# DMA engine outermost in the two weight tensors of an eight-core trunk kernel

## The chip, the cores and the metric

The kernel runs as one program on all eight cores of one Trainium2 chip (die 0 holds cores 0 to 3, die 1 cores 4 to 7). The cores don't talk to each other: each computes 64 of the 512 output tokens and reads every weight of the model for itself. The metric is device microseconds of the slowest core, the median of the timed runs. Lower is better.

## The reference, cut to what matters

Two layers of an encoder trunk on `x` (1, 512, 1024) in float32. Each layer runs three sub-layers, every one with its own RMS norm, a shift, a scale and a gate that come from a conditioning vector `c`:

```python
cond = jax.nn.silu(c)
for l in range(DEPTH):                                   # 2
    mod = (cond @ ada_w[l] + ada_b[l]).reshape(b, 9, 1, D_MODEL)
    sh1, sc1, g1, sh2, sc2, g2, sh3, sc3, g3 = ...       # the nine rows of mod
    h = modulate(rmsnorm(x, ffn1_norm[l]), sh1, sc1)
    x = x + 0.5 * g1 * swiglu(h, ffn1_wi[l], ffn1_wo[l])
    h = modulate(rmsnorm(x, mix_norm[l]), sh2, sc2)
    x = x + g2 * hybrid_mixer(h, ...)                    # attention, pooling, two convolutions,
                                                         # four sigmoid gates, one output projection
    h = modulate(rmsnorm(x, ffn2_norm[l]), sh3, sc3)
    x = x + 0.5 * g3 * swiglu(h, ffn2_wi[l], ffn2_wo[l])
return x
```

The inner width of a feed-forward (`swiglu`) is 2816. The weights are float32: 215 MiB of matmul weights and 72 MiB of `ada_w`, which only ever multiplies the one vector `cond`. That every core reads all of it is what makes the traffic.

## The kernel before, in words

**Layout on the host.** `_lay_out` cuts all matmul weights into tiles of 128 x 128 in the order of use, 16 tiles (`BLOCK`) to a block, 215 blocks (`BLOCKS`). The tensor `stream` holds them with the partition outermost: [128 partitions][215 blocks][16 tiles][128 columns]. So a block is 128 rows of 8 KB, one for each partition, 1720 KiB apart. `ada` holds `ada_w` the same way: [128][72 pairs of steps][2][1024], rows of 8 KB, 576 KiB apart.

**Ring.** In SBUF there are 13 slots (`SLOTS`) of 1 MiB. A slot takes a block of `stream` (then called `ring`, and `ring_lo` after VectorE has written the low parts over it) or a pair of `ada` steps (`ada_buf`). `load_order` (L187) sorts the 215 blocks and the 72 pairs by when they are used up, and `slot_plan` (L198) gives load n the slot n % 13.

**Queue.** One engine, SP, issues all 287 loads in that order from one loop (L530 to L546): it waits until the load that had the slot before has been used up (`mod_cols` for `ada`, `blocks_used` for blocks), then issues `dma_start`. The last block goes in two halves, the first 8 tiles and the last 8 (the last column block of the output projection). ScalarE's queue issues five small loads at the start (`c`, `x`, `masks`, `positions`, `small`). A load's completion adds 16 to the semaphore of its slot.

**Users.** TensorE multiplies straight from the ring (`weigh`, L583; `halves`, L603, in the last stage, where only 64 tokens are left) or, in two of the feed-forwards, from a high part that ScalarE copies out (`w_hi`, L1034) and a low part that VectorE leaves in the slot (`ring_lo`, L1358; products L693 to L695). VectorE uses the `ada` pairs (L1313), one pass of 1024 columns a step.

**What sets the order around the change.** The order of loads, the slots and the waits are fixed by hand before the program runs. The change touches the two tensors' layout in `_lay_out`, and the expressions by which SP's loop addresses them, two new helpers `block_rows` and `ada_rows`.

Of the kernel before, what the change touches and what calls it, by code (L numbers as in the profile page):

```python
# [34 lines left out]
P = 128  # L35
LAYERS = 2
SEQ = 512
D = 1024
DK = D // P
# [55 lines left out]

BLOCK = 16
SLOTS = 13
FFN_TILES = 2 * FK * DK + FK * DK
PROJ_TILES = 30 * DK
BRANCHES = ("sc", "conv", "pool", "attn")  # L100
# [3 lines left out]
BRANCH_TILES = sum(DK * (DK + n) for n in OWN_TILES.values())  # L104
LAYER_TILES = 2 * FFN_TILES + PROJ_TILES + BRANCH_TILES + DK * DK
BLOCKS = LAYERS * LAYER_TILES // BLOCK
# [5 lines left out]
ADA_BLOCK = 2  # L112
# [25 lines left out]
def ada_schedule():  # L138

    counts, order = {}, []  # L140

    def spread(kind, l, places, steps, at_once=1):
        for n in range(places):
            order.append((kind, l, n))
            counts[kind, l, n] = at_once * ((n + 1) * (steps // at_once) // places - n * (steps // at_once) // places)

    spread("start", 0, 2, ADA_FIRST)
    spread("units", 0, FK, 48)
    spread("out", 0, DK, 16)
    spread("conv", 0, 4, 4)  # L150
    spread("proj", 0, PROJ_PLACES, 14)
    spread("branch", 0, 4 * DK, 20)
    spread("ffn1", 0, FFN_HALVES, 6, at_once=ADA_BLOCK)
    spread("proj", 1, PROJ_PLACES, 8)
    spread("tail", 1, TAIL_PLACES, 12)
    assert sum(counts.values()) == ADA_STEPS
    steps, i = {}, 0
    for p in order:
        steps[p] = range(i, i + counts[p])
        i += counts[p]  # L160
    return steps


ADA_AT = ada_schedule()
FFN_START = (LAYER_TILES - FFN_TILES, LAYER_TILES)
HI_EARLY = 3
# [11 lines left out]
def used_up(place):  # L178
# [8 lines left out]
    if kind == "branch":  # L187
        return l * LAYER_TILES + FFN_TILES + PROJ_TILES + n * BRANCH_TILES // (4 * DK) + 24
    if kind == "ffn1":
        return (l + 1) * LAYER_TILES - FFN_TILES + n * HALF_BLOCK + 24  # L190
    if kind == "ffn0":
# [4 lines left out]
def load_order():  # L196

    at = [used_up(place) for place, steps in ADA_AT.items() for _ in steps]  # L198
    loads = [(float(b + 1), "weights", b) for b in range(BLOCKS)]
    for j in range(ADA_STEPS // ADA_BLOCK):  # L200
        done = MIXER_PAIRS[j] if j in MIXER_PAIRS else at[j * ADA_BLOCK + ADA_BLOCK - 1] / BLOCK
        loads.append((done, "ada", j))
    return [load[1:] for load in sorted(loads, key=lambda load: load[0])]


def slot_plan():

    loads = load_order()
    plan = [(kind, i, n % SLOTS, loads[n - SLOTS] if n >= SLOTS else None) for n, (kind, i) in enumerate(loads)]
    return plan, {(kind, i): (slot, n // SLOTS + 1) for n, (kind, i, slot, _) in enumerate(plan)}  # L210

# [15 lines left out]
def trunk_program(nc, io):  # L227
    ctx = ExitStack()
    with ctx:
        place = [(nc.sbuf_base + 31) // 32 * 32]  # L230

        def sb(name, shape, dt=F32):
            at = place[0]
            place[0] += (4 * int(np.prod(shape[1:])) + 31) // 32 * 32
            return nc.alloc_sbuf_tensor_at(name, shape, dt, offset=at)


        ring_at = place[0]
        ring = [sb(f"ring{s}", [P, BLOCK, P]) for s in range(SLOTS)]
        place[0] = ring_at  # L240
        ring_lo = [sb(f"ring_lo{s}", [P, BLOCK, P], F32R) for s in range(SLOTS)]
        place[0] = ring_at
        ada_buf = [sb(f"ada_buf{s}", [P, ADA_BLOCK, D]) for s in range(SLOTS)]
        x = sb("x", [P, DK, T])
# [83 lines left out]
        def sig(name, per_layer=1):  # L328
            return Signal(nc, ctx, name, per_layer)
# [4 lines left out]
        end_loaded = sig("end_loaded")  # L334
        slot_loaded = [sig(f"slot_loaded{s}") for s in range(SLOTS)]

# [175 lines left out]
        use((l, "y", 1), end_scaled, 0, 1)  # L512
        use((l, "act_turn", len(ROUNDS) - 1), act_copied, 0, len(ROUNDS) - 1)
        bank_of = {key: ps[n % 8] for n, (key, _, _) in enumerate(uses)}

        def par_col(l, name, i=0):
# [8 lines left out]

        block = ctx.enter_context(nc.Block())

        @block.sync
        def _(sp):
            sp.dma_start(mats[:], io["mats"]).then_inc(cond_loaded.sem, 16)  # L530
            for kind, i, slot, before in PLAN:
                if before is not None:
                    was, n = before
                    if was == "ada":
                        sp.wait_ge(mod_cols.sem, ADA_BLOCK * (n + 1))
                    else:
                        sp.wait_ge(blocks_used.sem, n + 1)
                if kind == "ada":
                    sp.dma_start(ada_buf[slot][:], io["ada"][:, i]).then_inc(slot_loaded[slot].sem, 16)
                elif i == BLOCKS - 1:  # L540
                    sp.dma_start(ring[slot][:, 0:BLOCK - DK, :],
                                 io["stream"][:, i][:, 0:BLOCK - DK, :]).then_inc(slot_loaded[slot].sem, 16)
                    sp.dma_start(ring[slot][:, BLOCK - DK:, :], io["stream"][:, i][:, BLOCK - DK:, :]).then_inc(
                        end_loaded.sem, 16)
                else:
                    sp.dma_start(ring[slot][:], io["stream"][:, i]).then_inc(slot_loaded[slot].sem, 16)  # L546
            for c in range(2):
                cols = slice(256 * c, 256 * c + 256)
                sp.wait_ge(end_added.sem, c + 1)
                sp.dma_start(io["out"][:, cols], end_x[:, cols]).then_inc(out_stored.sem, 16)  # L550
            sp.wait_ge(out_stored.sem, 32)

        @block.tensor
        def _(pe):
# [114 lines left out]
            def split_ffn(l, f):  # L669
# [14 lines left out]
                def used(half):  # L684
                    after_this(hi_used)
                    if (start + half * HALF_BLOCK) % BLOCK:
                        after_this(blocks_used)
# [55 lines left out]
                for kk in range(FK - LATE):  # L743
                    if kk == 4:
                        turn_act(len(SPLIT_ROUNDS) - 1)
                    for r, (first, _) in enumerate(SPLIT_ROUNDS):
                        if kk == first:
                            pe.wait_ge(act_lo_ready.sem, act_lo_ready(n, 2 * r + 1))
                    for c in range(2):
                        second(kk, c)  # L750
                    used(UP_HALVES + kk)
# [4 lines left out]
                for kk in late:  # L756
                    used(UP_HALVES + kk)
                tile[0] += FFN_TILES
                for c in range(2):
# [188 lines left out]
            def tail_ffn(l):  # L948
# [25 lines left out]
                for r, (_, width) in enumerate(ROUNDS):  # L974
                    for side in ("tail_gate", "tail_up"):
                        out = claim((l, side, r))
                        for kk in range(DK):
                            if (r, side) == (0, "tail_gate"):
                                pe.wait_ge(h_ready.sem, h_ready(l, DK + kk))
                            halves(out[:, 0:width * P], h[:, kk, OUT[l]:], width, kk == 0, kk == DK - 1,  # L980
                                   tail_ffn_done if kk == DK - 1 else None)
                        if r and side == "tail_gate":
                            turn_act(r - 1)
                    if r == 1:
                        by_token()
# [795 lines left out]
def _lay_out(inputs):  # L1781
    f = {name: np.asarray(a) for name, a in inputs.items()}
# [6 lines left out]
    stream = []  # L1789
# [27 lines left out]
    for l in range(LAYERS):  # L1817
# [50 lines left out]
        def cols(a):  # L1868
# [11 lines left out]
    i = np.arange(P)  # L1880
# [2 lines left out]
    turn[low + HD // 2, low] = -1.0  # L1883
    turn[low, low + HD // 2] = 1.0
    shared = {
        "stream": np.stack(stream).reshape(BLOCKS, BLOCK, P, P).transpose(2, 0, 1, 3),
        "ada": f["ada_w"].transpose(0, 2, 1).reshape(-1, ADA_BLOCK, P, D).transpose(2, 0, 1, 3),
        "c": f["c"].reshape(1, D),
        "small": np.concatenate([
            f["ada_b"].reshape(-1, P).T, *par,  # L1890
# [1 line left out]
        "mats": np.stack([np.ones((P, P), np.float32), (i[:, None] // HD == i // HD).astype(np.float32), turn,  # L1892
                          np.eye(P, dtype=np.float32)], axis=1),
    }
    shared = {name: np.ascontiguousarray(a) for name, a in shared.items()}
    before = T - CHUNK
    xs = np.concatenate([np.zeros((before, D), f["x"].dtype), f["x"].reshape(SEQ, D)])
# [32 lines left out]
```

## Time and profile before

| | |
|---|---|
| median of the timed runs | 924.83 us (924.45 to 926.61, 3 runs) |
| profiled execution | 918.29 us, span 916.5 us on the slowest core |
| TensorE / VectorE / ScalarE busy | 797.0 / 537.4 / 267.2 us (87 / 59 / 29%) |
| read from HBM | 302.39 MB per core, 330 GB/s over the span |
| SP's queue, share of 16 DMA engines | 96.6% |

The span runs from the first to the last instruction of a core; the execution's own time is 1.8 us longer. Busy times of engines overlap and don't add up to the span. A DMA share near 1 says that all 16 DMA engines always had a packet under way, not that they moved it at full speed.

### The profile page before, as it was taken

How to read it: one execution, taken by the hardware profiler on the slowest of the kernel's cores; microseconds unless marked ns; L12 is line 12 of the kernel's file. 1: busy time of each engine (PE TensorE's matmuls, PEld its weight loads, DVE VectorE, ACT ScalarE, POOL GpSimd, SP SyncE). 2: the span in 40 equal slices, each digit the busy share in tenths (PEclk: the TensorE clock that was granted, in tenths of full speed). 3: DMA queues.
4: the chain of work that ended last, by engine and by line, in shares of the span. 5: the costliest groups of instructions: out<-in, count | busy, mean ns of one | idle time of the engine just before them, and what ended most of it. 6: DMA issues, size and time to landing. Idle time of an engine off the chain costs nothing.

```text
span 916.5 us, 11495 instructions; the slowest of 8 cores (909.3 to 916.5 us)
## 1 busy us (share of the span) xinstructions
PE 797.0 (87%) x4595; PEld 650.6 (71%) x4595; DVE 537.4 (59%) x1117; ACT 267.2 (29%) x435; POOL 0.2 (0%) x4
## 2 busy tenths in 40 slices
PE   4099998799899879999899997999989985788886
PEld 2099988799899769999778776787889921232331
DVE  1946654524499966453588698998769862410000
ACT  1121100000201034112487575977631040030100
POOL 0000000000000000000000000000000000000000
PEclk9599999999999988888788899999989998868888
DMA  9999999999999999999999999999988899999997
GB/s 276 345 343 330 337 342 340 334 336 346 343 331 336 344 341 332 330 345 343 334 330 347 339 336 325 341 343 345 333 287 296 284 343 345 347 324 340 345 345 240
DMA packets 42392, 303.40 MB, mean 331 GB/s; under 512 B 4706, under 2 KB 5090, under 8 KB 5732
## 3 DMA queue, kind: packets, MB, share of 16 engines
q1 hardware_dynamic: 41904, 301.48, 96.6%
q10 hardware_dynamic: 436, 1.19, 0.4%
q8 instruction: 36, 0.59, 0.2%
q14 instruction: 16, 0.13, 0.0%
HBM read 302.39 MB, written 0.26 MB: 330 GB/s over the span
## 4 chain that ended last, share of the span: by engine, by line
PE 53%; DMA 26%; DVE 16%; ACT 3%; issue 2%; ACTq 0%; DVEq 0%; SPq 0%
PE bank L583 31%; DMA ring<-stream_in 24%; PE bank L693 6%; PE bank L695 6%; PE bank L694 6%; DVE ada_buf L1313 6%; DMA small<-small_in 2%; DVE conv_out L1536 2%; DVE odd_taps L1536 2%; DVE ring_lo L1358 2%; PE bank L603 1%; ACT w_hi L1034 1%; PE bank L628 1%; PE bank L724 0%; DVE rms L1324 0%
## 5 line engine op out<-in xcount | busy, mean ns | idle before, releaser
L583 PE MATMUL bank<-h,ring 128*128 128x128 f32 (+2 forms) x2176 | 315.6, 308 | 40.5 <-ACT h L1052 31.4
L583 PEld LDWEIGHTS bank<-h,ring 128*128 128x128 f32 x2176 | 308.0, 201 | 49.8 <-ACT h L1052 28.9
L1313 DVE SCALAR_TENSOR_TENSOR ada_buf<-ada_buf,cond 128x1024 f32<-128x1024 f32 x144 | 171.0, 1218 | 6.8 <-DMA ada_buf<-ada_in 6.8
L1358 DVE TENSOR_TENSOR ring_lo<-ring,w_hi 128x1024 fp32r<-128x1024 f32 x132 | 155.7, 1220 | 21.8 <-ACT w_hi L1034 21.1
L1034 ACT ACTIVATE w_hi<-ring 128x1024 fp32r<-128x1024 f32 x132 | 136.7, 1062 | 45.8 <-PE bank L693 41.9
L603 PE MATMUL bank<-ring,h 128*64 128x512 f32 (+2 forms) x384 | 83.8, 583 | 24.5 <-DMA ring<-stream_in 22.5
L693 PE MATMUL bank<-w_hi,h_hi 128*128 128x512 f32 x192 | 77.9, 406 | 12.0 <-DVE h_lo L1347 6.5
L603 PEld LDWEIGHTS bank<-ring,h 128*64 128x64 f32 x384 | 28.4, 153 | 74.4 <-issue 36.1
L695 PE MATMUL bank<-ring_lo,h_hi 128*128 128x512 f32 x192 | 76.6, 399 | 0.0
L694 PE MATMUL bank<-w_hi,h_lo 128*128 128x512 f32 x192 | 76.1, 396 | 0.0
L583 PE MATMUL bank<-first_act,ring 128*128 128x192 f32 x352 | 59.8, 334 | 4.2 <-DMA ring<-stream_in 4.2
L583 PEld LDWEIGHTS bank<-first_act,ring 128*128 128x128 f32 x352 | 59.5, 196 | 4.4 <-issue 4.4
L693 PEld LDWEIGHTS bank<-w_hi,h_hi 128*128 128x128 f32 x192 | 39.6, 206 | 21.2 <-issue 9.7
L1387 DVE SCALAR_TENSOR_TENSOR x<-bank,mod_gate,x 128x128 f32<-128x128 f32 (+2 forms) x40 | 12.1, 346 | 65.7 <-PE bank L583 52.7
L694 PEld LDWEIGHTS bank<-w_hi,h_lo 128*128 128x128 f32 x192 | 39.8, 207 | 7.2
L695 PEld LDWEIGHTS bank<-ring_lo,h_hi 128*128 128x128 f32 x192 | 39.4, 205 | 7.4
L1407 DVE TENSOR_TENSOR first_act<-silu,bank 128x192 f32<-128x192 f32 x22 | 7.8, 354 | 56.0 <-ACT silu L1075 56.0
L1075 ACT ACTIVATE silu<-bank 128x192 f32<-128x192 f32 x22 | 7.3, 331 | 113.2 <-PE bank L583 113.2
L1203 ACT ACTIVATE gate_sig<-bank,small 128x128 f32<-128x128 f32 x32 | 11.7, 367 | 89.1 <-PE bank L583 89.0
L1536 DVE SCALAR_TENSOR_TENSOR conv_out<-z,small,conv_out 128x128 f32<-128x128 f32 (+1 forms) x120 | 37.2, 310 | 0.0
L1493 DVE TENSOR_TENSOR tail_act<-tail_act,bank 128x512 f32<-128x512 f32 (+2 forms) x4 | 2.1, 520 | 57.6 <-PE bank L603 57.6
L1024 ACT ACTIVATE square<-x 128x128 f32<-128x128 f32 (+2 forms) x48 | 12.8, 313 | 79.0 <-DVE x L1387 75.8
(192 smaller groups left out, 719.9 us busy)
## 6 DMA issues: line engine op xcount, KB each, us to landing
ring<-stream_in SPq DMA_DIRECT2D x214, 1024.0 KB, 23.0
ada_buf<-ada_in SPq DMA_DIRECT2D x72, 1024.0 KB, 26.3
ring<-stream_in SPq DMA_DIRECT2D x2, 512.0 KB, 32.0
x<-x_in ACTq DMA_DIRECT2D x1, 768.0 KB, 10.8
small<-small_in ACTq DMA_DIRECT2D x1, 290.5 KB, 17.5
mats<-mats_in SPq DMA_DIRECT2D x1, 256.0 KB
out_x<-end_x SPq DMA_DIRECT2D x2, 128.0 KB, 1.8
angle_i<-positions_in ACTq DMA_DIRECT2D x1, 96.0 KB, 13.5
```

What stands on the lines that cost most here:

```text
L583: mm = nc.tensor.matmul(out, ring[slot_at(b)][:, i, :], rhs, start=start, stop=stop)
L603: mm = nc.tensor.matmul(out[CHUNK * j:CHUNK * j + CHUNK, :], tokens, ring[slot_at(b)][:, i:i + width, :].rearrange("p i m -> p (i m)"), st ...
L693: release(nc.tensor.matmul(result, a1, w1, start=first, stop=False))
L694: release(nc.tensor.matmul(result, a2, w1, start=False, stop=False))
L695: return nc.tensor.matmul(result, a1, w2, start=False, stop=last)
L1024: S.activation(square[:, m, t0:], x[:, m, t0:], ACT.Square).then_inc(square_ready.sem, 1)
L1034: S.activation(w_hi[g % HI_BUFS][:], ring[slot_at(b)][:, i:i + HALF_BLOCK, :], ACT.Copy).then_inc(hi_done.sem, 1)
L1203: S.activation(gate_sig[i % 2][:], bank_of[l, BRANCHES[b], m][:, 0:N], ACT.Sigmoid, bias=par_col(l, "b_gate", which * DK + m)).then_inc(si ...
L1313: V.scalar_tensor_tensor(w, w, 1.0, cond[:], ALU.mult, ALU.mult, accum_out=mods[:, i:i + 1]).then_inc(mod_cols.sem, 1)
L1358: V.tensor_tensor(ring_lo[slot_at(b)][:, i:i + HALF_BLOCK, :], ring[slot_at(b)][:, i:i + HALF_BLOCK, :], w_hi[g % HI_BUFS][:].bitcast(F32) ...
L1387: V.scalar_tensor_tensor(x[:, m, t0:], y, mod_gate[:, g, m:m + 1], x[:, m, t0:], ALU.mult, ALU.add).then_inc(x_updated.sem, 1)
L1536: ins = V.scalar_tensor_tensor(sums[t % 2], src, w, sums[t % 2], ALU.mult, ALU.add)
```

## The change

In the source tensors the partition dimension is split in 16 lanes of 8 partitions, and the lane becomes the outermost dimension, ahead of the block: `stream` is [16 lanes][215 blocks][8 partitions][16 tiles][128], `ada` is [16][72][8][2][1024]. Lane e holds partitions 8e to 8e + 7. A load's 128 rows of 8 KB now lie in 16 runs of 64 KB, and in each lane the run of the next block stands right behind. The bytes, the loads, their order, their slots, the waits and where each row lands are the same.

```diff
+LANES = 16
...
+        def block_rows(i):
+            return io["stream"][:, i]
+
+        def ada_rows(i):
+            return io["ada"][:, i]
...
                 if kind == "ada":
-                    sp.dma_start(ada_buf[slot][:], io["ada"][:, i]).then_inc(slot_loaded[slot].sem, 16)
+                    sp.dma_start(ada_buf[slot][:], ada_rows(i)).then_inc(slot_loaded[slot].sem, 16)
                 elif i == BLOCKS - 1:
                     sp.dma_start(ring[slot][:, 0:BLOCK - DK, :],
-                                 io["stream"][:, i][:, 0:BLOCK - DK, :]).then_inc(slot_loaded[slot].sem, 16)
-                    sp.dma_start(ring[slot][:, BLOCK - DK:, :], io["stream"][:, i][:, BLOCK - DK:, :]).then_inc(
-                        end_loaded.sem, 16)
+                                 block_rows(i)[:, :, 0:BLOCK - DK, :]).then_inc(slot_loaded[slot].sem, 16)
+                    sp.dma_start(ring[slot][:, BLOCK - DK:, :],
+                                 block_rows(i)[:, :, BLOCK - DK:, :]).then_inc(end_loaded.sem, 16)
                 else:
-                    sp.dma_start(ring[slot][:], io["stream"][:, i]).then_inc(slot_loaded[slot].sem, 16)
+                    sp.dma_start(ring[slot][:], block_rows(i)).then_inc(slot_loaded[slot].sem, 16)
...
-        "stream": np.stack(stream).reshape(BLOCKS, BLOCK, P, P).transpose(2, 0, 1, 3),
-        "ada": f["ada_w"].transpose(0, 2, 1).reshape(-1, ADA_BLOCK, P, D).transpose(2, 0, 1, 3),
+        "stream": np.stack(stream).reshape(BLOCKS, BLOCK, P, P).transpose(0, 2, 1, 3),
+        "ada": f["ada_w"].transpose(0, 2, 1).reshape(-1, ADA_BLOCK, P, D).transpose(0, 2, 1, 3),
...
+    shared["stream"] = shared["stream"].reshape(BLOCKS, LANES, P // LANES, BLOCK, P).transpose(1, 0, 2, 3, 4)
+    shared["ada"] = shared["ada"].reshape(-1, LANES, P // LANES, ADA_BLOCK, D).transpose(1, 0, 2, 3, 4)
```

## Rows read from the trace of the kernel before

**Rows 1.** Spans and granted clock of the cores: the shortest and the longest.

```profile
core: us from the first to the last instruction, mean granted TensorE clock
core 2: 909.3 us, clock 0.924
...
core 6: 916.5 us, clock 0.894
```

**Rows 2.** Page: the span in 40 slices, DMA share in tenths and rate.

```profile
DMA  9999999999999999999999999999988899999997
GB/s 276 345 343 330 337 342 340 334 336 346 343 331 336 344 341 332 330 345 343 334 330 347 339 336 325 341 343 345 333 287 296 284 343 345 347 324 340 345 345 240
DMA packets 42392, 303.40 MB, mean 331 GB/s; under 512 B 4706, under 2 KB 5090, under 8 KB 5732
```

**Rows 3.** Page, DMA queues: packets, MB, share of 16 engines' span.

```profile
q1 hardware_dynamic: 41904, 301.48, 96.6%
```

**Rows 4.** Page, DMA issues: count, KB each, median us from issue to landing.

```profile
ring<-stream_in SPq DMA_DIRECT2D x214, 1024.0 KB, 23.0
ada_buf<-ada_in SPq DMA_DIRECT2D x72, 1024.0 KB, 26.3
ring<-stream_in SPq DMA_DIRECT2D x2, 512.0 KB, 32.0
```

**Rows 5.** Windows by stage, core 6: busy us, granted clock, DMA share, GB/s.

```profile
20.00:40.00 20.00, 0.00 (x0) 0.00 (x0) 19.43 (x42) 3.24 (x6) 0.00 (x0) 0.50 1.00 344
46.00:114.00 68.00, 67.09 (x388) 62.81 (x389) 39.16 (x78) 10.19 (x24) 0.00 (x0) 0.97 0.99 336
...
665.00:740.00 75.00, 71.33 (x570) 64.41 (x570) 63.40 (x219) 14.31 (x33) 0.00 (x0) 0.95 0.89 294
740.00:806.00 66.00, 46.73 (x184) 14.40 (x182) 24.77 (x58) 12.81 (x26) 0.00 (x0) 0.84 0.99 346
806.00:908.00 102.00, 84.21 (x399) 31.99 (x395) 7.36 (x25) 11.79 (x30) 0.00 (x0) 0.79 0.99 336
```

**Rows 6.** Chain of waits in order of time: start us, us, what.

```profile
114.39 32.68 DMA ring<-stream_in
...
147.80 33.67 DMA ring<-stream_in
181.61 59.79 PE bank L583 x352
...
740.34 55.21 DMA ring<-stream_in x2
...
873.67 34.51 DMA ring<-stream_in
908.22 4.46 PE bank L603 x16
```

**Rows 7.** Waits for `ring`, 740 to 917 us, then 20 to 240 us.

```profile
PEld bank L603 <- DMA ring<-stream_in: 51.0, 28, 7.6
...
PE bank L583 <- DMA ring<-stream_in: 9.4, 8, 4.2
```

**Rows 8.** Timeline of the tail: the first matmuls of two loads that follow each other.

```profile
898.07 2.33 PE L603 MATMUL bank<-ring,act_in 128*64 128x512 f32 x8 [0.75 <-DMA ring<-stream_in]
...
901.18 2.33 PE L603 MATMUL bank<-ring,act_in 128*64 128x512 f32 x8 [0.78 <-DMA ring<-stream_in]
```

**Rows 9.** DMA view, 40 slices: of 665 to 735 us, then 740 to 908 us.

```profile
GB/s 295 314 314 346 351 328 318 159 384 155 295 286 192 393 215 403 197 398 206 407 215 370 154 412 89 370 178 239 370 248 346 192 337 304 281 286 295 300 332 346
...
GB/s 330 345 355 339 349 341 349 351 337 347 355 347 343 341 353 347 330 296 312 332 330 306 349 353 349 347 353 337 337 351 347 330 367 332 349 353 343 339 308 311
```

**Rows 10.** SP's issues at L546: duration in ns, least, median, most.

```profile
L546 SPq DMA_DIRECT2D ring<-stream_in x214: 327/328/6751, 5.6 to 873.7; - x107
```

**Rows 11.** Page: busy us and instructions of the engines.

```profile
PE 797.0 (87%) x4595; PEld 650.6 (71%) x4595; DVE 537.4 (59%) x1117; ACT 267.2 (29%) x435; POOL 0.2 (0%) x4
```

## The prediction, made before the changed kernel was run

> **What bounds the kernel now.** I read the cores first, then the page's slices and queues, then the windows by stage, the chain, the waits, and last the DMA view of two short stretches. All eight cores end within 7.2 us of each other [rows 1], so no single core is the case; I follow core 6. The DMA digit is 9 in all slices but four, 29 to 31 among them, and the rate stays near 340 GB/s [rows 2]. One queue moves 301.48 of the 303.40 MB and keeps its engines busy for 96.6% of the span [rows 3], by 214 whole loads of `ring`, 72 of `ada_buf` and two halves, 287 MiB in all [rows 4]. The windows give 336 to 346 GB/s at a share of 0.99 or 1.00 from 46 to 665 and again from 740 to 908 us. Only 665 to 740 has idle DMA engines (0.89, 294 GB/s): there every slot is full and the compute is the slower side [rows 5]. The chain of waits agrees: loads at 114 to 181 us and from 740 us to the end, engines in between [rows 6]. In the tail TensorE's weight loads wait 51.0 us for `ring` over 28 waits, before 240 us its matmuls 9.4 us [rows 7]. So 235 us (114 to 181, 740 to 908) are bound by transfers outright; between them compute binds, with transfers only about 8 us (0.11 of 75) from binding too. A faster stream wins little, a slower one soon costs its full length.
>
> How fast is one engine? In the tail a load is consumed every 3.11 us (898.07 to 901.18) [rows 8]. Each of 16 engines moves eight rows of 8 KB for it, so a row takes 3110/8 = 389 ns; from the mean of 340 GB/s over 740 to 908 us it is 16 x 8192/340 = 385 ns. In the stretch with idle gaps, where few loads are in flight, slices of 1.75 us reach 403, 407 and 412 GB/s [rows 9]: a row then takes 16 x 8192/412 = 318 ns. That is the free rate. The 67 ns between 318 and 385 is what crowding costs today.
>
> **What the change removes, adds and moves.** No instruction of TensorE, VectorE or ScalarE is touched, no wait, no slot and no order in the queue: nothing is added there and I cost that at zero. The number of issues (288) and the bytes stay. The rows of a load stay 8 KB, since each lands in one partition, so I expect as many packets (42392) and no gain per packet. SP spends 327 to 328 ns on an issue, against 3.1 us between loads [rows 10]; a source pattern with one dimension more could even double that and stay hidden behind transfers already queued, some 7 loads deep (median landing 23.0 us at 3.1 us each, [rows 4]). That leaves two things which do change.
>
> First, where an engine reads. Today its eight rows of a load lie 1720 KiB apart in `stream` and 576 KiB apart in `ada`; after, 64 KB in one run. The steps between engines remain 64 KB times 215 and times 72, as now. No trace here shows what a longer run is worth. From above it should not beat by much the best sustained slices of the tail: 355 GB/s (one has 367) against 340 [rows 9]. From below, the weakest slices there have 296 GB/s. I take 340, as most rows do: zero, with +-3%.
>
> Second, which partitions an engine writes. The new source has an outermost dimension of 16, the target one of 128. If sixteen engines share it, engine e can only get lane e, and the host code puts partitions 8e to 8e+7 in it. The old source has 128 on both sides and could be dealt out in any grouping. If today's grouping gives each engine a way of its own into SBUF and eight neighbours straddle two ways, then two engines use each way, four rows at one and four at the other. Two engines that meet share it; each row then takes 2 x 318 = 636 ns. Two that run half a load apart never meet and pay nothing. Nothing restores the good offset: all start the first load together, and an engine ahead of its partner by some rows stays ahead by them. No row of this trace shows the grouping or the sharing, so the price is bounded by the nearest rows: 318 ns a row (never met; in practice today's 385) to 636 ns (always met), or 340 down to 206 GB/s.
>
> The rule that speaks against this change is in the Trainium skill, page SBUF — State Buffer, section Door 1: the DMA port swizzle. It says that partitions p and p+32 share one of 16 ports, four neighbours each, and that a port carries about 27.2 GB/s; page DMA: Bandwidth & Descriptors, section The descriptor swizzle, says that a transfer of 128 partitions is dealt out so that each engine has one port. By that, lanes e and e+4 would share two ports, and in step sixteen engines would move 218 GB/s, an estimate of 303.4/0.218 = 1392 us for the transfers. No row here shows a port; the free rate of 412 GB/s is at least no higher than that page's 435 for all sixteen.
>
> **The sum.** An offset drawn at random makes four of eight rows meet. A load lands only when its slowest engine is done, there are eight pairs, and loads begin in step; I take five of eight: 318 x (1 + 5/8) = 517 ns a row, 4.14 us a load, 254 GB/s. 287 loads x 4.136 = 1187 us. The other 1.92 MB at 254 GB/s: 7.5 us. The first issue at about 1.2 us; after the last landing 916.5 - 908.2 = 8.3 us of matmuls, sum and store [rows 6]. Span 1204 us. At 254 GB/s the stream is below the pace of every window, the weakest of which is 294 GB/s [rows 5], so it binds throughout and the 13 slots hide nothing. The profiled execution took 918.29 us at a span of 916.5, so +1.8; the median of the timed runs, 924.83, lies another 6.5 above. Forecast: 1212 us. With three of eight rows met it is 437 ns, 287 x 3.50 + 6.5 + 9.5 + 8.3 = 1028 us; with all eight, 287 x 5.09 + 9 + 9.5 + 8.3 = 1488 us.
>
> TensorE would have 797 us of work in that [rows 11], 2.8 us per 4.14 us. It idles more, and its granted clock is 0.50 (1.2 of 2.4 GHz) while it idles at 20 to 40 us but 0.79 in the tail, where it already waits for every load [rows 5]. I add nothing for it; at 0.50 throughout, the work would be about 797 x 0.9/0.5 = 1430 us and could itself bind.
>
> **Rivals.**
> Nothing happens. The grouping doesn't matter or an engine's way in isn't shared, and runs of 64 KB read as 8 KB do. For: the crowding of today is between many streams, whatever their order. Then 925 us, within 0.3% (2.8 us), which is about what a measurement of this kernel can tell.
> Longer runs read faster. Crowding shrinks and the tail goes at 350 instead of 340 GB/s. This pays only where transfers bind: 235 us x 3% = 7 us, 918 us; with the best slices' 355 GB/s 10 us, 915 us. Against more: 9.4 us of waits are all that TensorE can win before 240 us, and 240 to 740 us is compute. For: the row of 385 ns has 67 ns to give. Page HBM Reference of the Trainium skill, section Specifications, gives about 358 GB/s as a core's half of the memory that two share; by that the gain would end at 235 x (1 - 340/358) = 12 us, an estimate.
> The runs read slower by a few per cent without any sharing, as sixteen long runs at a common step of 64 KB multiples crowd the same places more often: from 340 to 325 GB/s, transfers 4.6% longer over the 884 us that 287 x 8 x 385 ns make, less the 8 us idle now: 925 + 41 - 8 = 958 us. Against it: the steps between engines are unchanged.
>
> **How the numbers follow.** Sharing: 0.68, centre 1212, own range 1028 to 1488 us. Nothing: 0.13. Faster: 0.11. Mildly slower: 0.08. Faster by over 0.3%: 0.11; within: 0.13; slower: 0.76. The range of 8 in 10 has to hold cases of both signs: from 915 us, which leaves out a sixth of the faster case, to 1430, which leaves out about 0.12 at the top of the first.
>
> **What would show it.** Right: the DMA share stays at 9 in all slices while the rate is near 250 GB/s, with the packet count unchanged; a load every 4.1 us in the tail; slices 29 to 31 no longer apart; TensorE waiting for `ring` for hundreds of us; landing medians of over 40 us, as up to 13 loads wait. The forecast is wrong if the rate stays at 340 GB/s: then grouping costs nothing, and the sign comes from the tail's rate alone. It is wrong in size if the rate is even over time but at 206 (always in step) or over 290 (mostly apart), or if TensorE's granted clock sits at 0.50 and TensorE is busy throughout. Fewer packets, or a longer issue on SP, would say that the transfer was cut otherwise than I think.

## The result and the profile after

The changed kernel takes 1243.31 us (median of 4 executions, 1216.97 to 1277.53), against 924.75 us before on the same chip. The ratio is 1.321, 95% interval 1.3177 to 1.3243; it compares executions in the fast state alone, for the changed kernel those of 1217 and 1227 us, which is why it lies below 1243/925. The profiled execution took 1226.62 us, with a span of 1224.8 us on core 5.

The page of the changed kernel: the span in 40 slices and the DMA queue, the chain by engine, and the issues, with the columns of [rows 2], [rows 3] and [rows 4].

```profile
DMA  9999999999999999999999999999999999999997
GB/s 217 230 230 230 230 232 233 234 239 247 249 247 247 246 245 253 249 251 260 259 265 259 255 273 277 285 290 276 277 259 243 246 240 242 241 241 243 243 238 187
DMA packets 42392, 303.40 MB, mean 248 GB/s; under 512 B 4706, under 2 KB 5090, under 8 KB 5732
q1 hardware_dynamic: 41904, 301.48, 100.3%
...
DMA 78%; PE 11%; DVE 6%; SPq 2%; ACT 2%; issue 1%; another core or an unknown queue 0%; DVEq 0%; ACTq 0%
...
ring<-stream_in SPq DMA_DIRECT2D x214, 1024.0 KB, 45.2
ada_buf<-ada_in SPq DMA_DIRECT2D x72, 1024.0 KB, 46.3
```

The packets and bytes are those of [rows 2], the DMA engines are busy from end to end, and they move 248 GB/s instead of 331. A load lands after 45 us instead of 23 [rows 4]. The rate has a shape: 230 GB/s for the first seven slices, then up to 290 and back to 240. Every core begins near that floor (228 to 239 GB/s over 20 to 120 us); where each goes from there is its own:

```profile
core 2: 1071.4 us, clock 0.872
...
core 5: 1224.8 us, clock 0.867
```

These are the fastest and the slowest core, 153 us apart, where [rows 1] has 7 us for all eight, though all run the same program. In the DMA view core 2, the fastest, reaches 331 GB/s, core 5 no more than 290. Core 2's slices:

```profile
GB/s 218 234 239 242 250 251 258 278 275 280 274 270 272 269 261 263 267 261 253 284 294 303 295 297 315 325 325 319 305 323 311 303 297 318 323 321 327 331 308 187
```

The single packets in the traces say the same. Of the 8 KB packets that began between 40 and 60 us, the median took 309 ns on each of the eight cores before, and two thirds or more took under 350 ns; after, the median took 572 to 597 ns and none under 350.

The windows of core 5 (as [rows 5]) and its waits show transfers binding nearly everywhere. TensorE is busy for 173 of 240 us from 60 to 300, and in the tail for 164 of 287 us. Only from 870 to 930 us is it busy for 57 of 60 us, and there too the DMA share is 1.02, so the transfers didn't stand still for it.

```profile
60.00:300.00 240.00, 172.73 (x858) 161.91 (x859) 78.11 (x149) 11.02 (x29) 0.00 (x0) 0.87 1.02 234
730.00:870.00 140.00, 115.06 (x500) 88.58 (x500) 100.78 (x118) 83.35 (x103) 0.00 (x0) 0.96 1.02 282
870.00:930.00 60.00, 56.73 (x467) 55.36 (x468) 50.02 (x193) 14.31 (x33) 0.00 (x0) 0.94 1.02 262
930.00:1217.00 287.00, 163.69 (x677) 55.89 (x675) 45.44 (x108) 24.70 (x56) 0.00 (x0) 0.80 1.01 241
```

```profile
PEld bank L610 <- DMA ring<-stream_in: 145.4, 42, 12.1
...
PE bank L590 <- DMA ring<-stream_in: 128.5, 50, 6.6
PE bank L610 <- DMA ring<-stream_in: 116.3, 50, 10.4
DVE ada_buf L1320 <- DMA ada_buf<-ada_in: 111.0, 29, 8.5
```

The timeline of the tail gives the pace: 4.39 us from load to load, against 3.11 in [rows 8].

```profile
1200.46 1.94 PE L610 MATMUL bank<-ring,act_in 128*64 128x512 f32 x8 [0.85 <-DMA ring<-stream_in]
1204.85 2.52 PE L610 MATMUL bank<-ring,act_in 128*64 128x512 f32 x8 [2.45 <-DMA ring<-stream_in]
```

### The profile page after: what moved, and what is told of

It reads as the page before. It is cut to its first block, busy times and chain, and to the rows that moved or that the text cites. A ratio compares the mean times of both kernels' runs of the same rounds, so it can differ in the third digit from the quotient of the medians.

```text
span 1224.8 us, 11495 instructions; the slowest of 8 cores (1071.4 to 1224.8 us)
## 1 busy us (share of the span) xinstructions
PE 866.7 (71%) x4595; PEld 682.6 (56%) x4595; DVE 540.2 (44%) x1117; ACT 262.8 (21%) x435; POOL 0.2 (0%) x4
## 2 busy tenths in 40 slices
DMA packets 42392, 303.40 MB, mean 248 GB/s; under 512 B 4706, under 2 KB 5090, under 8 KB 5732
## 4 chain that ended last, share of the span: by engine, by line
DMA 78%; PE 11%; DVE 6%; SPq 2%; ACT 2%; issue 1%; another core or an unknown queue 0%; DVEq 0%; ACTq 0%
DMA ring<-stream_in 75%; PE bank L590 5%; DMA ada_buf<-ada_in 3%; PE bank L700 2%; PE bank L701 2%; PE bank L702 1%; DVE ring_lo L1365 1%; SPq L546 1%; DVE conv_out L1543 1%; PE bank L610 1%; DVE odd_taps L1543 1%; ACT w_hi L1041 1%; SPq L553 1%; PE bank L635 1%; DVE ada_buf L1320 0%
## 5 line engine op out<-in xcount | busy, mean ns | idle before, releaser
L590 PE MATMUL bank<-h,ring 128*128 128x128 f32 (+2 forms) x2176 | 352.4, 327 | 142.4 <-DMA ring<-stream_in 101.5
L590 PEld LDWEIGHTS bank<-h,ring 128*128 128x128 f32 x2176 | 339.7, 216 | 157.4 <-issue 96.7
L610 PE MATMUL bank<-ring,h 128*64 128x512 f32 (+2 forms) x384 | 97.1, 645 | 90.4 <-DMA ring<-stream_in 88.5
L1041 ACT ACTIVATE w_hi<-ring 128x1024 fp32r<-128x1024 f32 x132 | 133.2, 1056 | 113.1 <-DMA ring<-stream_in 106.8
L590 PE MATMUL bank<-first_act,ring 128*128 128x192 f32 x352 | 64.4, 346 | 20.0 <-DMA ring<-stream_in 20.0
L590 PEld LDWEIGHTS bank<-first_act,ring 128*128 128x128 f32 x352 | 62.1, 204 | 22.3 <-DMA ring<-stream_in 13.9
L700 PE MATMUL bank<-w_hi,act_hi 128*128 128x512 f32 x88 | 37.6, 428 | 19.6 <-DVE ring_lo L1365 19.6
L610 PE MATMUL bank<-ring,act_in 128*64 128x512 f32 x88 | 28.0, 767 | 16.0 <-DMA ring<-stream_in 16.0
```

The costliest lines, as they stand in the source:

```text
L590: mm = nc.tensor.matmul(out, ring[slot_at(b)][:, i, :], rhs, start=start, stop=stop)
L610: mm = nc.tensor.matmul(out[CHUNK * j:CHUNK * j + CHUNK, :], tokens, ring[slot_at(b)][:, i:i + width, :].rearrange("p i m -> p (i m)"), st ...
L700: release(nc.tensor.matmul(result, a1, w1, start=first, stop=False))
L1041: S.activation(w_hi[g % HI_BUFS][:], ring[slot_at(b)][:, i:i + HALF_BLOCK, :], ACT.Copy).then_inc(hi_done.sem, 1)
```

## The experiments

The runs answer three theories. Theory A, the prediction's: an engine now writes eight neighbouring partitions; engines e and e + 4 of each half (0 to 7 and 8 to 15) then take turns on two ways into SBUF. No view of the profile names the engine of a packet, so who shares what is tested by what each kernel's rate does. Rival B: long runs are slow to read. Rival C: a source pattern of two outer dimensions is slow in itself.

### Only the grouping: rows where they were (e1)

```diff
+            return io["stream"][:, 0:P // LANES * BLOCKS].rearrange("l (r b) t c -> l r b t c", b=BLOCKS)[:, :, i]
...
+        lanes = shared[name].transpose(1, 0, 2, 3).reshape(LANES, P // LANES * n, *shared[name].shape[2:])
+        shared[name] = np.concatenate([lanes, lanes[:, :1]], axis=1)
```

> The source pattern has 16 outermost entries of 8 rows as in the changed kernel, but the rows lie where the kernel before has them: 1720 KiB (stream) and 576 KiB (ada) apart, with 8 KB of padding per lane so that the pattern can't be merged into one of 128 rows. Only the grouping of rows on engines changes against the kernel before. Theory A (two engines share a way into SBUF because an engine writes eight neighbouring partitions): as slow as the changed kernel, 1180 to 1290 us, the first slices at 228 to 232 GB/s. Rival B (reading 64 KB in one run is slow): 920 to 930 us, 340 GB/s.

Measured: 1216.86 us (1176 to 1244, 5 executions; before 929 on that chip). The DMA view of the profiled core:

```profile
GB/s 218 232 230 231 231 231 238 242 241 243 238 240 283 308 305 317 288 254 246 251 246 245 239 240 242 246 275 274 330 287 247 241 239 239 236 236 237 237 241 177
```

The same floor and the same wandering, with rows as far apart as before the change. In its packets too the median at 40 to 60 us is 573 to 600 ns. B falls: the length of runs is not needed for the loss. The pattern has two outer dimensions here as in the changed kernel, so C is left to e3.

### Only the reading: the block outermost (e2), and lanes of four partitions (e3)

```diff
-LANES = 16
+LANES = 32          # e3; e2 has no lanes: stream is [block][128][16][128], rows by io["stream"][i]
```

> The block is outermost in both tensors: a load is 1 MiB in one piece, and the source pattern has 128 entries again. The reads are as long as they can be, the grouping on engines should be that of the kernel before. Theory A: no slower than before, 905 to 930 us; what it gains under 925 is what longer runs are worth. Rival B (long runs are slow to read): well above 950 us.

> 32 lanes of 4 partitions instead of 16 of 8, else the changed kernel: a load is 32 runs of 32 KB, each lane's next run right behind. 32 entries and groups of 4 allow the old grouping (an engine has two groups of four partitions 32 apart), 16 entries do not. Theory A: 905 to 930 us. Rival B: above 1000 us, since runs are still four rows long. Rival C (any source pattern with two outer dimensions is slow, whatever its grouping): about 1200 us.

Measured: e2 930.1 us, ratio to before 1.0014 (0.997 to 1.0058). e3 931.95 us, ratio 1.0027 (0.997 to 1.0084). The kernel before took 929.45 us on that chip, so both are as fast as before, though e3 lies 2 us above my range. The tail of e2 (window as in [rows 5], DMA share and GB/s last):

```profile
806.00:908.00 102.00, 71.31 (x397) 27.91 (x395) 8.84 (x28) 12.39 (x31) 0.00 (x0) 0.97 1.00 339
```

339 GB/s with a load in one piece of 1 MiB, 336 with rows 1720 KiB apart. With 32 KB runs (e3, core 4) it is 337. Longer runs are worth nothing that could be measured, and neither cure nor cost. The median 8 KB packet at 40 to 60 us takes 309 ns in both, as before. e3 has the changed kernel's form of pattern, two outer dimensions, and none of its loss, so C falls. Its issues on SP, duration least, median and most:

```profile
L553 SPq DMA_DIRECT2D ring<-stream_in x214: 534/535/6532, 6.9 to 891.6; - x107
```

535 ns instead of the 328 of [rows 10], at an unchanged time: the second dimension costs SP 207 ns an issue and the kernel nothing.

### Engines set apart at the start (e4, e5)

```diff
+            for at, k in ((0, 12), (12, 8), (20, 4)):
+                sp.dma_start(ahead[at:at + k], io["stream"][0:k, 0, 0:4]...).then_inc(ahead_loaded.sem, 16)
```

Apart from the waits for these three transfers (VectorE once, SP once after 13 loads) everything else is the changed kernel; e5 has `0:2` for `0:4`.

> The changed kernel with three transfers ahead of the first load, of 32 KB for each of the engines 0 to 11, 0 to 7 and 0 to 3: engines 0 to 3 then start twelve rows late, 4 to 7 eight, 8 to 11 four. Engines e and e + 4 of each half, which in theory A share two ways into SBUF, so begin four rows out of step. They write a part of SBUF that is unused until then; VectorE waits for them once. Theory A: the first 50 us and more run at 320 to 345 GB/s instead of 230, then the rate sinks as the offsets drift; in all 1000 to 1180 us. Rivals B and C: no change against the changed kernel, 1217 to 1280 us, first slices at 230 GB/s.

> As e4_offset_start, with transfers of 16 KB instead of 32 KB ahead: engines e and e + 4 begin two rows out of step instead of four. Theory A: two rows of four meet in each half of a load. With 575 ns a row for two engines that meet (the 228 GB/s of the changed kernel's first slices) and 318 ns alone, four rows take 2 x 575 + 2 x 318 = 1786 ns instead of 2300 or 1272: about 290 to 300 GB/s in the first 50 to 100 us, between the 230 of no offset and the 320 to 338 of four rows. Rivals (no sharing): 230 GB/s.

Measured: e4 1165.51 us (1120 to 1222, 5 executions), e5 1176.24 us (one). DMA view of 40 to 60 us, core 5: the changed kernel, then e5, then e4.

```profile
DMA packets 635, 4.60 MB, mean 230 GB/s; under 512 B 74, under 2 KB 74, under 8 KB 74
```

```profile
DMA packets 744, 5.42 MB, mean 271 GB/s; under 512 B 82, under 2 KB 82, under 8 KB 82
```

```profile
DMA packets 927, 6.73 MB, mean 337 GB/s; under 512 B 105, under 2 KB 105, under 8 KB 105
```

Same layout, same pattern, same loads: on this core the stream runs at 337 GB/s with four rows of offset, against 343 to 346 before the change, with two in between, with none at 230. On all eight cores the same 20 us have 297 to 337 GB/s with four rows, 234 to 307 with two and 228 to 235 with none.

The packets of 8 KB on core 5 take a median of 316 ns with four rows, where 309 was the median before, and 584 with none; with two rows they fall into both kinds, 11% under 350 ns and 55% at 500 ns or more. This is the experiment that shows the mechanism: what costs is when two engines meet.

Over 20 to 120 us the eight cores had 228 to 239 GB/s without offset, 295 to 333 with four rows, and 234 to 303 with two, where I had said 290 to 300. Two of the cores with two rows gained nothing (234 and 235). In e4 the gain isn't kept: later on each core falls to 231 to 258 GB/s in some slice, and some climb past 300 again. Its executions of 1120 to 1222 us reach up to those of the changed kernel (1217 to 1278), so the early rate and not the total is the evidence.

### Transfers alone (m1, m2, m3, m6)

215 loads of 1 MiB into 10 slots, each waiting for its slot's last load; nothing is computed and the output is left at zero. m1 has the layout of before, m3 the changed one, m6 is m3 with the transfers of e4 ahead. m2 has the block in one piece, as 64 rows of 16 KB into partitions 0 to 63. The line is m3's; m1 and m2 address `stream` by their own layouts.

```diff
+                sp.dma_start(ring[s][0:rows], io["stream"][:, n], max_dma_last_dim=8192).then_inc(loaded[s], 16)
```

> Transfers alone: 215 loads of 1 MiB from the layout of before into 10 slots of SBUF, nothing computed, the output left at zero. Each load waits for its slot's last load. All theories: 340 to 350 GB/s throughout, 215 x 1.0486 MB / 345 GB/s = 653 us. The difference from 924.83 x 215/287 = 693 us is what compute adds to the transfers of before.

> Transfers alone: the same 215 loads of 1 MiB, but each of 64 rows of 16 KB (in descriptors of 8 KB) into partitions 0 to 63 only; the block lies in one piece. Nothing computed, the output left at zero. Theory A with the port map (64 partitions reach 8 of 16 ways, two engines on each all the time, whatever their offset): a constant 228 GB/s as in the changed kernel's first slices, 225.4 MB / 0.228 = 989 us, and no drift upwards. If what two engines share is not a way into SBUF but something on the reading side: 340 GB/s, 665 us.

> Transfers alone: as m1 with the changed layout, 16 lanes of 8 rows. Nothing computed, the output left at zero. Theory A: starts at 228 to 232 GB/s and drifts up unevenly from core to core, 215 loads in 780 to 960 us. If the slow rate of the changed kernel came from the interplay with compute (slots that come free late): 340 GB/s.

> m3_16_lanes (transfers alone, changed layout, output left at zero), which ran flat at 223 to 232 GB/s on every core, with the three transfers of e4_offset_start ahead of the first load, so that engines e and e + 4 begin four rows out of step; nothing else differs. Theory A (two engines take turns on two ways, and keep whatever offset they have): 320 to 345 GB/s from the start and, since nothing moved the offsets in m3, to the end: 225.7 MB in 655 to 710 us, as fast as m1_128_rows (674 us). If it begins fast and falls back to 230, being in step is where pairs go by themselves: 750 to 1000 us. Rivals B and C (reading of lanes, or the form of the pattern): about 1010 us as m3.

Measured, one execution each: m1 674.1 us (I had said 653), m2 1108.66 us, m3 1014.58 us, m6 912.91 us. DMA views: m1 core 0, m2 core 0, m3 core 3, m6 core 1, then m6 core 0.

```profile
GB/s 267 339 334 338 338 339 339 340 341 336 342 343 344 339 335 338 345 343 340 343 334 341 346 343 341 331 337 348 342 339 332 339 343 345 349 327 341 344 337 268
```

```profile
GB/s 194 208 206 207 206 208 206 207 206 208 206 207 206 208 206 206 206 208 207 206 206 207 208 206 207 206 208 206 207 206 208 206 206 206 207 208 206 206 207 184
```

```profile
GB/s 213 231 232 232 230 231 231 233 231 231 230 233 231 231 232 232 231 232 232 231 230 233 231 231 233 231 231 231 233 231 232 232 231 231 233 232 230 233 231 200
```

```profile
GB/s 156 252 253 254 254 254 254 253 253 254 254 253 252 251 252 252 252 252 251 252 252 253 251 252 250 252 251 251 253 251 252 251 252 253 251 252 252 252 252 201
...
GB/s 144 306 307 305 310 309 307 305 308 309 307 306 300 301 299 301 300 301 301 299 300 299 298 299 297 299 298 301 303 303 302 302 302 303 302 289 291 304 308 198
```

m1 against m3: 340 against 231 GB/s in the middle of these cores, with no compute beside them. m2: with half the partitions the rate is flat, 204 to 206 GB/s over the span on every core, though the block is read in one piece; by theory A offsets can't help there, since both engines of a pair always write the same way. Its median 8 KB packet takes 638 to 654 ns, a little over twice the 309 of m1. I had said 228 GB/s. The Trainium skill, page SBUF — State Buffer, section Door 1: the DMA port swizzle, says that 64 partitions reach no more than 8 of the 16 ports, with about 218 GB/s as the limit; the 205 here agrees in kind and lies 6% below.

m3 did not do what I expected: it stayed flat at 223 to 234 GB/s instead of drifting up. m6 is not what I expected either (340 GB/s and 655 to 710 us). After its first slices each core stays near a level of its own between 250 and 310; the largest moves are core 2, which climbs from 256 to 290, and core 5, from 251 to 272. So an offset is kept for hundreds of microseconds, in step or not, when transfers run alone. Why the level isn't 340 stays open. Pairs still meet: on core 1, at 252 GB/s, 68% of the 8 KB packets take 500 ns or more. That not all pairs began four rows apart, and that a load waits for its slowest pair, would explain it, but the same three transfers gave e4 297 GB/s or more on every core at 40 to 60 us.

### What moves the offsets in the whole kernel (m4, m5)

Theory F: the fetching of code pushes the engines of a pair apart. Rival G: something else of the whole kernel does, the waits for slots or the small loads. m4 adds 12000 memsets on VectorE to m3, m5 the five small loads of ScalarE's queue.

> m3_16_lanes (transfers alone, changed layout, output left at zero) with 12000 memsets of one column on VectorE beside them, which need nothing from the transfers; their code has to be fetched by the DMA engines, in 16 KB packets on the instruction queue, some 45 of them against 0 in m3. Theory F (what takes pairs of engines out of step in the changed kernel is the fetching of code, one packet on one engine at a time): the rate leaves the flat 223 to 232 GB/s of m3 while the memsets run and wanders between 230 and 340, differently on each core. Rival G (something else of the whole kernel, the waits for slots or the five small loads of ScalarE's queue): flat at 223 to 232 GB/s, about 1010 us.

> m3_16_lanes (transfers alone, changed layout, output left at zero) with the five small loads that ScalarE's queue issues at the start of the whole kernel. Rival G in its first form (these loads set the engines of a pair apart at the start): the rate rises above 232 GB/s, at the start or as it drifts. Theory F: flat at 223 to 232 GB/s.

Measured, one execution each: m4 1059.88 us, m5 1018.13 us. The pages of their profiled cores, m4 then m5:

```profile
GB/s 208 223 224 225 223 224 224 224 223 225 225 223 218 218 202 218 207 205 213 212 203 217 205 206 212 211 202 219 223 226 224 223 225 223 224 225 225 225 228 55
...
q14 instruction: 96, 0.79, 0.3%
```

```profile
GB/s 218 225 227 226 227 225 225 226 226 226 226 226 224 223 223 223 224 222 223 222 224 222 223 224 223 223 223 223 223 223 222 224 223 223 223 223 224 225 225 196
```

96 code packets lifted nothing (the rate even sank to 202 to 219 in the middle, and on no core did more than one slice exceed 233), so theory F falls, at least for this kind of packet: the whole kernel also fetches 36 packets of 16 KB on another queue. In m5 seven cores stay within 222 to 233 GB/s and one climbs from 234 to 239. These five loads aren't the cause either. No run has slots that compute frees late, the other half of rival G, so what sets pairs moving in the whole kernel stays open.

### One tensor alone (e6)

`ada` in lanes, `stream` as before.

> One part of the change alone: ada in 16 lanes of 8 rows, stream as before. 72 of 287 loads then have the new grouping. Theory A: an ada load costs an engine 8 x 575 = 4.6 us in step instead of 3.08, a stream load 3.08 as before: 72 x 1.5 = 110 us more transfers at most, less where pairs drift apart. Most ada loads (56 of 72) are used before 450 us, where transfers bind or nearly so; the idle 8 us at 665 to 740 are lost: 980 to 1040 us. Rivals B and C (nothing shared): below 950 us.

Measured: 1118.15 us, ratio 1.2278 (1.2232 to 1.2323), against 913.89 before on that chip. A quarter of the loads costs 200 us, against 110 at most by my sum. Its page:

```profile
GB/s 219 253 265 267 234 240 242 245 248 223 245 264 278 242 227 241 245 248 244 234 295 320 318 290 326 318 326 342 343 347 234 219 263 238 256 342 335 346 374 213
...
ring<-stream_in SPq DMA_DIRECT2D x214, 1024.0 KB, 35.8
ada_buf<-ada_in SPq DMA_DIRECT2D x72, 1024.0 KB, 46.4
```

Where `ada` loads are in the mix (slices 1 to 19) the rate is 223 to 278; where they are few (slices 21 to 29, about one load in twenty), 290 to 347. My sum took loads one at a time. With some 10 in flight, an engine in an `ada` load can meet engines in `stream` loads too, and the packets bear that out: from 100 to 550 us 38% of the loads are `ada`, but 62 to 76% of the 8 KB packets, by core, take 500 ns or more, where it was about 16% before the change. So the other loads are charged as well.

## Why the prediction came out as it did

**The mechanism** was right: two engines share something, and the price depends on whether they meet. e1 shows that the grouping does it without the longer runs, e2 and e3 that neither the longer runs nor the form of the pattern does it, e4 and e5 that it depends on the engines being in step. That what they share lies on the writing side is argued and not shown alone: m2 writes half the partitions and is slowest, and the slow kernels read in three ways (64 KB runs, rows 1720 KiB apart, a block in one piece). One premise held for transfers alone (m3, m6) and not for the whole kernel: that an engine ahead of its partner stays ahead. There the rate moves from 230 to 290 and back.

**The size**, 1212 us against 1243, is near for reasons that partly cancel. The row of two engines that meet was priced 636 ns, twice the free 318; the first slices give 16 x 8192/230 = 570, and only m2, where pairs share all the time, costs as much (638 to 654). The number of rows that meet was taken as five of eight. With 570 ns that would have been (3 x 318 + 5 x 570)/8 = 475 ns and about 1115 us. The profiled mean is 16 x 8192/248 = 528 ns, which with 318 and 570 makes (528 - 318)/252 x 8 = 6.7 of eight. The 318 for a row that doesn't meet was too cheap as well: it comes from stretches with few loads in flight, while a full stream with no pair meeting needs 385 ns (340 GB/s, [rows 9] and m1), the "in practice" value that the sum didn't take. With 385 it is (528 - 385)/185 x 8 = 6.2 of eight. So the row that meets was 66 ns too dear, the one that doesn't some 67 too cheap, and the share of meeting rows too small: the argument that all begin in step and nothing restores the good offset was there, and the middle value between it and a random offset gave it too little weight. The sum also has no term for the slowest of eight cores: their mean is 261 GB/s, or 502 ns a row, and core 5's 248 set the time. That 1212 came so near is therefore partly luck. The estimate of 218 GB/s in step lies 5% under the 230 of the first slices. Beside the 287 loads there are 2.5 MB and not 1.92, which is 2 us.

**Longer runs**: taken as zero with 3% either way. e2 and e3 confirm it: the intervals of their ratios run from 0.997 to 1.0058 and 1.0084. The rival of a gain in the tail has no support: 336, 337 and 339 GB/s there with runs of 8 KB, 32 KB and 1 MiB. The rival of slower reading falls by e1 and e2. Its counter-argument, that the steps between engines stay the same, took for granted that an engine has eight neighbouring rows today as well, which the prediction's own second point denies.

**SP's issue**: I allowed for twice 327 ns, hidden. The least is 536 in the changed kernel, and e3 shows that this is hidden. But the median at L553 is 3362 ns, which I had not foreseen:

```profile
L553 SPq DMA_DIRECT2D ring<-stream_in x214: 536/3362/9767, 7.2 to 1169.3; - x107
```

SP is held in the issue itself while many loads are queued. In m3, with 10 slots and a landing of 46.9 us, the median is 537 ns, so 10 loads in flight at this landing time were not enough for it. It cost nothing more, since the DMA engines were never without work. The prediction had called a longer issue a sign that the transfer is cut otherwise; with 42392 packets as before and the same 535 ns in the fast e3, it was none.

**What the profile was to show**: DMA share 9 throughout, packets unchanged, slices 29 to 31 no longer apart, landing over 40 us (45), waits of hundreds of us on `ring`: all there. The tail has 4.4 us a load, not 4.1. "Near 250 GB/s" holds for the mean alone: the rate runs from 230 to 290, and no step foresaw that cores would end 153 us apart. TensorE's granted clock was 0.80 to 0.96 in the windows where it had work; its work grew from 797 to 867 us. The chain puts 11% of the span down to it, but the DMA share was 1.01 or more up to 1217 us, so it didn't hold the transfers up, as assumed.

## What to carry to other kernels

Look at the outermost dimension of both sides of a load before the length of its runs: 128 rows on both, or 32 groups of four, kept 16 engines out of each other's way here, 16 groups of eight cost a third of the time. A DMA queue that is busy at 9 in every slice says nothing of its speed; compare GB/s with the same bytes moved alone (m1), and look at all cores: here a spread of 153 us where there had been 7 came with engines that met by chance.

## What the runs showed that I had not expected

- Offsets between engines last when transfers run alone: m3 held 231 GB/s on core 3 for 960 us, and m6 held 252 on one core and 302 on another, in the same program.
- Two engines in step get 230/8 = 28.8 GB/s between them, more than the 412/16 = 25.8 GB/s of one engine in the free stretches of [rows 9]; two that share for good (m2) get 205/8 = 25.6. Why the second is lower stays open. Theory A reads both as what one way into SBUF carries, with eight in use at a time.
- An issue with two outer dimensions takes SP 535 ns instead of 328.
- The transfers of before, alone, run at 336 to 337 GB/s over the span (m1), as fast as beside the compute.
